# First mixer of a two-layer network: the norm's rows loaded nine blocks ahead instead of eight

**Trace summary.** One profiled execution on the slowest core, in us unless ns is written; L12 is line 12 of the kernel. 1 busy time (PEld: TensorE's weight loads), 2 busy tenths in 40 slices (PEclk: granted clock), 3 DMA queues, 4 the chain that ended last, 5 costly groups with the idle time before them and its releaser, 6 DMA issues.

```text
span 5288.2 us, 70746 instructions; the slowest of 8 cores (5271.8 to 5288.2 us)
## 1 busy us (share of the span) xinstructions
PE 4927.4 (93%) x24650; PEld 2322.7 (44%) x25136; DVE 1832.1 (35%) x3003; ACT 1586.4 (30%) x3159; POOL 866.0 (16%) x1085
## 2 busy tenths in 40 slices
PE   6999999899998999999999999996778769999999
PEld 3444444344444444444444444443334334444444
DVE  1222222465665222222222222226687742222222
ACT  2111121255554121121111112116676632222221
POOL 1000000244444000000100000012444430000000
PEclk9999999999999999999999999998898889999999
DMA  9533444422223854444731111141122153111111
GB/s 171 95 88 86 90 85 104 136 77 75 80 81 114 191 107 91 94 99 100 180 112 52 52 48 48 56 120 47 57 73 72 69 171 112 52 48 48 48 56 48
DMA packets 130148, 467.44 MB, mean 88 GB/s; under 512 B 18072, under 2 KB 30376, under 8 KB 127016
## 3 DMA queue, kind: packets, MB, share of 16 engines
q1 hardware_dynamic: 89224, 313.93, 17.7%
q0 software_dynamic: 40576, 148.94, 15.9%
HBM read 445.56 MB, written 166.25 MB: 116 GB/s over the span
## 4 chain that ended last, share of the span: by engine, by line
PE 80%; DVE 6%; issue 4%; DMA 4%; ACT 3%; POOL 1%; SPq 1%; another core or an unknown queue 0%; DVEq 0%; ACTq 0%; POOLq 0%
PE PA L505 22%; PE PB L510 22%; PE PC L528 22%; PE PC L1266 2%; PE PA L814 2%; PE PD L196 1%; PE PB L628 1%; DMA stage<-e_w_out 1%; PE PB L717 1%; DMA xld<-hA 1%; DMA hA<-xres 1%; PE PA L710 1%; PE PB L648 1%; PE PA L754 1%; DVE tA L1697 1%
## 5 line engine op out<-in xcount | busy, mean ns | idle before, releaser
L505 PE MATMUL PA<-xnT,wg 128*128 128x512 bf16 x5506 | 1322.2, 380 | 17.5 <-DMA wg<-ffn_wgu 7.0
L510 PE MATMUL PB<-xnT,wg 128*128 128x512 bf16 x5515 | 1320.7, 380 | 6.0
L528 PE MATMUL PC<-wd,hT 128*128 128x512 bf16 x5520 | 1218.1, 380 | 20.0 <-DMA wd<-ffn_wd 13.6
L430 ACT ACTIVATE sil<-PA 128x512 f32<-128x512 f32 x704 | 419.9, 596 | 2622.6 <-PE PA L505 2548.5
L460 DVE TENSOR_TENSOR hT<-sil,PB 128x512 bf16<-128x512 f32 x704 | 484.1, 688 | 1861.2 <-PE PB L510 1819.2
L528 PEld LDWEIGHTS PC<-wd,hT 128*128 128x128 bf16 x5632 | 551.1, 98 | 681.8 <-issue 19.2
L510 PEld LDWEIGHTS PB<-xnT,wg 128*128 128x128 bf16 x5632 | 551.0, 98 | 666.0 <-issue 2.1
L505 PEld LDWEIGHTS PA<-xnT,wg 128*128 128x128 bf16 x5632 | 545.9, 98 | 650.1 <-issue 17.6
L164 POOL TENSOR_SCALAR ms<-ss 128x1 f32<-128x1 f32 x224 | 52.5, 235 | 3285.9 <-ACT xnt L158 2820.0
L472 DVE SCALAR_TENSOR_TENSOR xres<-PC,xres 128x512 f32<-128x512 f32 x256 | 176.7, 691 | 1007.6 <-PE PC L528 897.2
L158 ACT ACTIVATE xnt<-xld 128x1024 bf16<-128x1024 f32 x192 | 201.2, 1048 | 165.1 <-DMA xld<-hA 138.3
(11 more groups left out here) (270 smaller groups left out, 4017.4 us busy)
## 6 DMA issues: line engine op xcount, KB each, us to landing
hA<-xres SPq DMA_DIRECT2D x96, 512.0 KB, 2.8
xld<-hA SPq DMA_DIRECT2D x96, 512.0 KB, 4.6
xres<-hA SPq DMA_DIRECT2D x96, 512.0 KB, 4.0
wgu_bf<-ffn_wgu POOLq DMA_DIRECT2D x24, 1408.0 KB, 15.9
hB<-xres SPq DMA_DIRECT2D x64, 512.0 KB, 2.9
xld<-hB SPq DMA_DIRECT2D x64, 512.0 KB, 4.7
xres<-hB SPq DMA_DIRECT2D x64, 512.0 KB, 4.4
wg<-wgu_bf POOLq DMA_DIRECT2D x30, 1024.0 KB, 19.1
```

What stands on the lines that cost most here:

```text
L430: act.activation(V.sil[idx % 2][:, :], V.Q[idx % 2][:, :], AF.Silu).then_inc(*V.S["silu"].tick(n))
L505: ins = pe.matmul(V.Q[idx % 2][:, :], w[:, k, 0, c], xnT[:, k, :], start=(k == 0), stop=(k == 7))
L510: ins = pe.matmul(V.Q[2 + idx % 2][:, :], w[:, k, 1, c], xnT[:, k, :], start=(k == 0), stop=(k == 7))
L528: ins = pe.matmul(V.Q[4 + dh][:, :], V.hT[:, f, j * 128:(j + 1) * 128], V.wd[:, f, dh * 512:(dh + 1) * 512], start=(f == 0), stop=(f == NF ...
```

**Timings so far.**

- time, median of 3 runs: 5285.21 us
- the profiled execution's own time: 5289.78 us
- its span (core 2, the slowest): 5288.2 us
- PE busy: 4927.4 us, 93%
- DVE busy: 1832.1 us, 35%
- ACT busy: 1586.4 us, 30%
- POOL busy: 866.0 us, 16%
- granted TensorE clock, mean over the cores: 0.974 to 0.976

**Reference program.**

```python
def rmsnorm(x, w):
    xf = x.astype(jnp.float32)
    y = xf * lax.rsqrt(jnp.mean(xf * xf, axis=-1, keepdims=True) + EPS)
    return (y * w.astype(jnp.float32)).astype(x.dtype)

def reference(x, ...):
    h = x
    for layer in range(DEPTH):                    # DEPTH = 2
        h = h + 0.5 * swiglu(rmsnorm(h, ffn1_norm[layer]), ffn1_wgu[layer], ffn1_wd[layer])
        hn = rmsnorm(h, mix_norm[layer])
        if layer % 2 == 0:
            h = h + even_mixer(hn, ...)           # retention (4 heads) and gla (4 heads), gates, w_out
        else:
            h = h + odd_mixer(hn, ...)
        h = h + 0.5 * swiglu(rmsnorm(h, ffn2_norm[layer]), ffn2_wgu[layer], ffn2_wd[layer])
    return rmsnorm(h, final_norm)

def even_mixer(hn, w_in, w_lr_up, b_lr, head_norm_w, w_out):
    rq, rk, rv, rg, gq, gk, gv, gg, glr = split_cols(hn @ w_in, EVEN_SPLITS)
    ret = retention(rotary(rq), rotary(rk) * RET_DK ** -0.5, rv)
    go = gla(gq, gk * GLA_DK ** -0.5, gv, log_a)
    o = concatenate([head_rms(ret) * silu(rg), head_rms(go) * silu(gg)]) * head_norm_w
    return o @ w_out
```

**Patch.** In `even_sp` the prologue loads the rows of blocks 4 to 8 instead of 4 to 7, and step `s` of the loop loads those of block `s + 9` instead of `s + 8`. Within SyncE's program the load of a given block thus moves from behind one store to in front of it: block `s + 8` was loaded after the store of block `s - 2`, and is now loaded after the store of block `s - 3` and before that of block `s - 2`. There are as many loads as before, of the same size, into the same two buffers; each still waits until the block two before it has been scaled. `norm_load_sp` itself turns a block number past the end of the pass into one of the next pass.

```diff
 def even_sp(V, sp, p):
-    for j in range(4, min(8, V.NG)):
+    more = 4 if p + 1 in V.passes else 0
+    for j in range(4, min(9, V.NG + more)):
         norm_load_sp(V, sp, p, j)
-    q = p + 1 if p + 1 in V.passes else None
     for s in range(V.NG + 1):
         t, c = divmod(s, 4)
         if c == 0 and t + 1 < V.NT:
             even_rope_load_sp(V, sp, p, t + 1)
-        if s + 8 < V.NG:
-            norm_load_sp(V, sp, p, s + 8)
-        elif q and s + 8 < V.NG + 4:
-            norm_load_sp(V, sp, q, s + 8 - V.NG)
+        if s + 9 < V.NG + more:
+            norm_load_sp(V, sp, p, s + 9)
         if s < V.NG:
             res_load_sp(V, sp, p, s)
         if s >= 1:
             res_store_sp(V, sp, p, s - 1)
```

**After the run.** Change in run time: -0.37%.

The changed kernel takes 5268.24 us (median of 9 runs), and its time over that of the kernel before is 0.9963, with a 95% interval from 0.9950 to 0.9976: 0.37% faster, which is 19.6 us of 5285. It is 5274.6 us for the kernel before (24 dies, measured with the experiments) and 5256.6 us for the changed kernel (16 dies, measured in its own series), 18 us less.

A forecast was written before the change was run, and what follows sets the result against it. TensorE was taken to set the first mixer's pace, briefly held up by ScalarE and its late norm load. Of 24.1 us of vg waits 7 stay, 17 can go, less 2 for VectorE: 15 us saved, 5270 us, range 5254 to 5285.

The forecast's parts named there:

- ScalarE's 55.7 us of waiting for `xld` go: First mixer, 1020 to 1620 us: the square's 22 waits for the transfer into xld, 55.7 us, should all but go.
- the load goes out at the same moment and finds its buffer free: SyncE's norm load: still right behind a store, for a block squared a step later; buffer's scaling ended 11 us before.
- TensorE's waits for `vg` would fall by 17 us: Between 1020 and 1620 us: 27 waits, 24.1 us; handover of 0.25 us each, 7 us, stays; 17 us can go.
- the time saved is the waits saved: First mixer: only waiting that reached TensorE counts; 17 us less 2 us gives 15 us, 0.3% of the time.
- The step that the prediction worked through: vg's matmuls over at 1213.63 us, late square ended at 1213.88, TensorE went on at 1216.96, about 3 us late.
- TensorE is held up by it in most steps: First mixer: TensorE sets the pace but in most steps waits a moment for ScalarE, and ScalarE for the norm's load.
- 2 us would turn into waits for VectorE: Part of TensorE's 17 us may become waits for VectorE, whose work per step is unchanged; 2 us taken off.
- late residual rows could make it 5301 us: Counter-case: SyncE 0.5 us late with residual rows in each of 32 steps, kernel 16 us later; 11 us slack against it.

The follow-up runs named there:

- the load in front of the store: Against the kernel before: the norm's load issued ahead of the store, but only after both sums of that block and behind the next tile's tables; 5275.1 us, 0.9974.

**Why the prediction was right, and which of its steps were not.**

The prediction, 5270 us, was 15 us or 0.3% faster; measured were 5268.24 us and a ratio of 0.9963 (0.9950 to 0.9976). **The main cause: before, the load of the norm's rows reached ScalarE too late in the first step of each tile, so that TensorE stood still for 1.7 to 4.4 us (2.4 us on average) for `vg`, the copy that ScalarE makes behind the norm's square and the gate, and often went on at half clock. Loaded a block earlier the rows are there. The wait fell to 0.80 us (10.4 us less per core in the whole mixer: 26.3 to 15.9 us) and the half-clock stretches of steps 1 to 27 went (6.8 us per core to none), and these steps took 551.0 us instead of 567.5.** With ScalarE made late again in these steps by extra squares, and the loads left early, steps 1 to 27 took 568.6 us.

- That ScalarE's 55.7 us of waiting for `xld` go: right. No such wait is left in the stretch.
- That the load goes out at the same moment and finds its buffer free: right, it follows the store as before (in one step the load started at 1281.65 us, behind the two tables), and the square no longer waits for it.
- That TensorE's waits for `vg` would fall by 17 us, of 24.1, since only 0.25 us per wait is the handover between the engines: mis-sized. They fell to 15.3 us in that stretch, by 9. In the step from which the 0.25 us were read, 2.34 us lie between the end of the late square and the start of the copy `vg`, and 1.28 us of them are a table load for the gate, which the prediction did not name. In the steps in which the gate has a table load of 1.28 us a wait of 0.80 us stays, however early the square is; the trace of before had these waits of 0.80 us already, in the step before each late one. The page "ScalarE: Activation LUTs" of the Trainium skill gives about 1283 ns for the table load itself, in its section "What ACT_TABLE_LOAD costs", and the trace has 1283 ns for each; the drain of about 1380 ns that the page adds does not show here, the load starting 0.02 us behind the instruction before it and the gate 0.01 us behind the load.
- That the time saved is the waits saved: this is the step that failed. It left out the clock. Beside the 10.4 us of waits, 6.8 us per core came in steps 1 to 27 from the matmuls that had run at 1.2 GHz behind the standstills, about 1.7 us for each stretch, four of them on core 2. Added up that is 17.2 us, where these steps became 16.5 us shorter, so the two overlap a little. The step that the prediction worked through was such a one: behind TensorE's standstill up to 1216.96 us the small matmuls start 0.11 us apart instead of 0.06.
- That TensorE is held up by it in most steps: wrong. Only some 9 of the 55.7 us reached TensorE as a wait, as the square of an ordinary step ends about when the gate's matmuls do. Putting the tables behind the load, with the load where it was, gave steps 1 to 27 the same 551.0 us, while ScalarE still waited 49.8 us for `xld`.
- That 2 us would turn into waits for VectorE: no such new wait was seen; TensorE's waits for the rotary units of VectorE were 10.5 us before and 11.1 us after, between 1020 and 1620 us on core 2.
- That late residual rows could make it 5301 us: did not come. No wait of VectorE for the residual load stands in either profile's list for the mixer.

So the direction and the path from the load over ScalarE to TensorE were right, and the sum came out near by luck, because two errors went opposite ways: 7 us too much in waits, and a clock that was not counted, 6.8 us in steps 1 to 27 and 3.0 us more in the last tile.

What stays open: in the last tile, where no block is squared, kernels differ by 2 to 3 us (78.2 us with the change, 80.8 to 81.6 us with all others) through half-clock stretches, although the waits are the same. On core 6 before, such a stretch begins at 1653.59 us, where TensorE has just stood still 1.74 us for the copy `oT` ahead of the output projection; on core 2 after, the same wait of 1.73 us, up to 1633.45 us, is followed by full clock. The difference is 2.6 of the 19.1 us that the mixer gained from its first to its last output projection, and the runs don't show why the changed kernel mostly escapes them.

**What to carry to other kernels.**

Look for the step in which several late things meet: an instruction that waits for a transfer, a table load behind it, and other transfers issued ahead of it. A sum of waits over all steps hides it; list the waits of the engine that sets the pace one by one, and price only those above what is left when the data is early. Where that engine stands still for some 2 us or more, look at the granted clock behind it: here 31 of 48 such waits, 2.4 us long on average, were followed by a stretch at half clock that cost up to 1.7 us more.

**What the runs showed of the hardware.**

- Standstills of TensorE and half clock, counted in the first steps of a tile among steps 1 to 27, over the cores of the table: before, 31 of 48 waits of 1.69 to 4.35 us; with ScalarE late by extra squares, 35 of 48 waits, all of 2.63 or 2.64 us; with the load in front of the store, 5 of 48 waits of 1.22 to 2.50 us, the five being 1.93 us or longer; with waits of 0.80 us none. The length alone does not decide: a wait of 3.71 us on core 7 before was followed by full clock, and in the last tile half clock follows waits of 1.74 us. No threshold follows from this. A stretch mostly cost 1.4 to 1.7 us.
- A 512 KB load, from its start to the square that waits for it, on core 2: 4.1 to 5.4 us behind a store alone, 5.5 to 6.3 us behind a store and the two tables, and 5.5 to 6.1 us in front of the store but behind the tables. The tables cost it about 1.4 us; the store ahead of it shows no cost when the tables are there.
- With the load early, steps 1 to 27 took 550.9 to 551.0 us on all eight cores; before they took 559.2 to 572.5 us. The spread between the cores was the late load and the clock behind it.
